# A decoder layer's linear attention: the samples' old states in their own product, their new states in one pass per sequence on 96 rows

## The diff under test

1. The old-state products leave the gate products. A new product `os` comes first in each head: q (32 sample tokens at a time) is the stationary side and a sequence's old state of 256 columns moves, 8 matmuls of 32 output rows each, in a bank of its own. ScalarE copies the bank to `old_out`, and in the `o` stage four fp32 matmuls of 32 columns against cut columns of the identity (`own_rows`) turn each sequence's own rows and add them.
2. In `kvs` the rows are now 96: keys high, keys low, keys high again of 32 tokens, against v high, v high, v low. One matmul makes the state of one sequence. The keys and the mask are held in two groups of 4 sequences.
3. The scores `a` are made as 64x64 blocks on the diagonal and taken over with one copy per block row for all heads.

```diff
-               [("o", h, 0), ("o", h, 1), ("g", 2 * h), ("kv", h, 0), ("kv", h, 1), ("g", 2 * h + 1)]
+               [("os", h), ("g", 2 * h), ("kv", h, 0), ("kv", h, 1), ("g", 2 * h + 1), ("o", h, 0), ("o", h, 1)]
...
+        old_out = sq[:, :, 0:2 * 128].rearrange("p v (g n) -> p v g n", g=2)
+        own_rows = ar[:, CONST:CONST + 160].rearrange("p (j k) -> p j k", k=40)[:, :, 0:8]
...
-                    last = mm(o[0:n, h * n:(h + 1) * n], ke[:, h, t0:t0 + n], qe[:, h, t0:t0 + n], start=True, stop=True)
+                    for p0 in range(0, n, C):
+                        at = h * n + p0
+                        last = mm(o[p0:p0 + C, at:at + C], ke[:, h, t0 + p0:t0 + p0 + C], qe[:, h, t0 + p0:t0 + p0 + C],
+                                  start=True, stop=True)
...
-                        mm(outs[vc][:, s0:s0 + L], ss_st[h % 2][:, b, vc * 128:(vc + 1) * 128],
-                           q[:, h, s0:s0 + L], start=b == 0, stop=False, skip_group_check=True)
...
-                weights_times("g", 2 * h, xt, between=old_states(0))
+                o = claim(("os", h))
+                for g in range(2):
+                    for j in range(4):
+                        last = mm(o[32 * j:32 * j + 32, g * DV:(g + 1) * DV], q[:, h, NP + 32 * g:NP + 32 * g + 32],
+                                  ss_st[h % 2][:, 4 * g + j, :], start=True, stop=True)
+                last.then_inc(full(("os", h))[0], 1)
+                weights_times("g", 2 * h, xt)
...
                 pe.wait_ge(sp_ready, 4 * (h + 1))
+                pe.wait_ge(old_ready, h + 1)
...
+                    for g in range(2):
+                        s0 = NP + 32 * g
+                        last = mm(o[:, s0:s0 + 32], old_out[:, vc, g, :], own_rows,
+                                  start=False, stop=g == 1, skip_group_check=True)
                     last.then_inc(full(("o", h, vc))[0], 1)
...
-                        for a in range(2):
-                            last = mm(o[:, half * DV:(half + 1) * DV], klm[:, 2 * i + half, :], v_s[h % 2][:, a, :],
-                                      start=a == 0, stop=a == 1)
+                        last = mm(o[:, half * DV:(half + 1) * DV], klm[0:96, 2 * i + half, :], v_s[h % 2][0:96, i // 2, :],
+                                  start=True, stop=True)
...
-                A(klt[:, t, :] if t < 2 else klt_s[0:NS, :], bank(("kt", t))[0:n, :], ACT.Copy).then_inc(klt_ready, 1)
+                if t < 2:
+                    A(klt[:, t, :], bank(("kt", t))[0:n, :], ACT.Copy).then_inc(klt_ready, 1)
+                    continue
+                for g in range(2):
+                    for p0 in (0, 32):
+                        last = A(klt_s[g][p0:p0 + 32, :], bank(("kt", t))[32 * g:32 * g + 32, :], ACT.Copy)
+                last.then_inc(klt_ready, 1)
...
-                for p0 in (0, NS):
-                    last = A(v_s[h % 2][p0:p0 + NS, 0, :], v[0:NS, 2, h * DV:(h + 1) * DV], ACT.Copy)
+                own = v[0:NS, 2, h * DV:(h + 1) * DV]
+                A(v_s[h % 2][0:NS, :, :], own.unsqueeze(1).broadcast_to([NS, 2, DV]), ACT.Copy)
+                for g in range(2):
+                    last = A(v_s[h % 2][NS:NS + 32, g, :], own[32 * g:32 * g + 32, :], ACT.Copy)
                 last.then_inc(vs_high, 1)
+                act.wait_ge(*full(("os", h)))
+                if h:
+                    act.wait_ge(*full(("rms", h - 1)))
+                A(old_out, bank(("os", h))[:, :].rearrange("p (g v n) -> p v g n", g=2, v=2), ACT.Copy).then_inc(old_ready, 1)
...
-            V.tensor_tensor(klt_s[NS:, :], bank(("kt", 2))[0:NS, :], klt_s[0:NS, :], ALU.subtract).then_inc(kls_ready, 1)
+            V.tensor_copy(group_mask, cst("bmask", p=96))
+            for g in range(2):
+                rows = slice(32 * g, 32 * g + 32)
+                last = V.tensor_tensor(klt_s[g][NS:NS + 32, :], bank(("kt", 2))[rows, :], klt_s[g][rows, :], ALU.subtract)
+            last.then_inc(kls_ready, 1)
...
-                V.tensor_tensor(klm, klt_s[:, h * 128:(h + 1) * 128].unsqueeze(1).broadcast_to([128, B, DK]),
-                                cst("bmask").unsqueeze(2).broadcast_to([128, B, DK]), ALU.mult)\
-                    .then_inc(klm_ready, 1)
+                for g in range(2):
+                    last = V.tensor_tensor(klm[0:96, 4 * g:4 * g + 4, :],
+                                           klt_s[g][0:96, h * 128:(h + 1) * 128].unsqueeze(1).broadcast_to([96, 4, DK]),
+                                           group_mask.unsqueeze(2).broadcast_to([96, 4, DK]), ALU.mult)
+                last.then_inc(klm_ready, 1)
```

More of the change, by code:

```diff
@@ L96 @@
 for _name, _n in (("ident", 128), ("ones", 128), ("pmask", 128), ("smask", 64), ("upto", 128),
-                  ("iota64", 64), ("iota32", 32), ("bmask", B), ("rcnt", 64)):
+                  ("iota64", 64), ("iota32", 32), ("bmask", 4), ("rcnt", 64)):
     CST[_name] = (NCST, _n)
@@ L118, in constants @@
     put("iota32", np.arange(32))
-    put("bmask", p[:, None] % NS // L == np.arange(B))
+    put("bmask", p[:, None] % 32 // L == np.arange(4))
     t = np.arange(16)
@@ L249, in build @@
         o_parts = (reg_r(VR, 8 * NT, 8), reg_r(OT, 8 * NT, 8))
+        group_mask = ar_r[0:96, CONST + CST["bmask"][0]:CONST + CST["bmask"][0] + 4]
         pg = (reg_r(QR, 4 * NT, 4), reg_r(KLT, 4 * NT, 4))
@@ L272, in build @@
         klm = reg_r(KR, B * DK, B)
-        klt_s = ar_r[:, KLT + 1024:KLT + 1536]
+        klt_s = (ar_r[:, KLT + 1024:KLT + 1536],
+                 ring_r[:, XLOW:XLOW + 2, :].rearrange("p s n -> p (s n)")[:, KC * NT + 1024:KC * NT + 1536])
         v_s = [ring_r[:, XLOW:XLOW + 2, :].rearrange("p s n -> p (s n)")[:, KC * NT + 512 * i:KC * NT + 512 * (i + 1)]
@@ L395, in build @@
         sq_ready = sem("sq_ready")
+        old_ready = sem("old_ready")
         ot_ready = sem("ot_ready")
@@ L775, in split, with weights_times @@
                 pe.wait_ge(split_ready, 2 * n + half)
-            def weights_times(kind, i, rhs, chunks=KC, per_unit=2, between=None):
+            def weights_times(kind, i, rhs, chunks=KC, per_unit=2):
                 n = UNIT_NO[(kind, i // per_unit)]
@@ L784, in weights_times @@
                 for c in range(chunks):
-                    if between is not None:
-                        between(c)
                     for a, b in THREE:
@@ L894, in _ @@
             for h in range(HEADS):
-                outs = [claim(("o", h, vc)) for vc in range(2)]
                 pe.wait_ge(ss_in[h], 16)
-                def old_states(vc):
-                    def one(b):
-                        s0 = NP + b * L
-                        mm(outs[vc][:, s0:s0 + L], ss_st[h % 2][:, b, vc * 128:(vc + 1) * 128],
-                           q[:, h, s0:s0 + L], start=b == 0, stop=False, skip_group_check=True)
-                    return one
-                weights_times("g", 2 * h, xt, between=old_states(0))
+                o = claim(("os", h))
[5 more added lines that the diff above has]
+                weights_times("g", 2 * h, xt)
                 if h == 0:
@@ L908, in _ @@
                     pe.wait_ge(v_ready, 1)
-                for half in range(2):
-                    o = claim(("kv", h, half))
-                    for c2 in range(2):
+                pair = [claim(("kv", h, half)) for half in range(2)]
+                for c2 in range(2):
+                    for half in range(2):
                         p0 = half * C
-                        last = mm(o[:, c2 * DV:(c2 + 1) * DV], klt[p0:p0 + C, c2, h * 128:(h + 1) * 128],
+                        last = mm(pair[half][:, c2 * DV:(c2 + 1) * DV], klt[p0:p0 + C, c2, h * 128:(h + 1) * 128],
                                   v[p0:p0 + C, c2, h * DV:(h + 1) * DV], start=True, stop=True)
-                    last.then_inc(full(("kv", h, half))[0], 1)
-                weights_times("g", 2 * h + 1, xt, between=old_states(1))
+                        if c2 == 1:
+                            last.then_inc(full(("kv", h, half))[0], 1)
+                weights_times("g", 2 * h + 1, xt)
                 if h == 0:
@@ L919, in _ @@
                 pe.wait_ge(sp_ready, 4 * (h + 1))
+                pe.wait_ge(old_ready, h + 1)
                 for vc in range(2):
-                    o = outs[vc]
+                    o = claim(("o", h, vc))
                     f0 = h * DV + vc * 128
@@ L924, in _ @@
                         mm(o[:, t0:t0 + n], v[0:n, t, f0:f0 + 128], at_[0:n, t, h * n:(h + 1) * n],
-                           start=False, stop=False, skip_group_check=True)
+                           start=t == 0, stop=False, skip_group_check=True)
                     for c in range(1, NP // C):
-                        last = mm(o[:, c * C:(c + 1) * C], sp_st[:, h % 2, c - 1, vc * 128:(vc + 1) * 128],
-                                  q[:, h, c * C:(c + 1) * C], start=False, stop=c == NP // C - 1,
-                                  skip_group_check=True)
```

(36 more changed lines are left out.)

## The computation

```python
NP, B, L = 256, 8, 8        # 256 prompt tokens; 8 sequences of 8 sample tokens
HEADS, DK, DV, C = 4, 128, 256, 64

def step(s, inp):            # per chunk: C = 64 prompt tokens, or the L = 8 of a sample sequence
    qc, kc, vc, gc = inp
    b = jnp.cumsum(gc, axis=1)
    b_ref = b[:, C // 2:C // 2 + 1]
    a = jnp.einsum('bihd,bjhd->bhij', qc * jnp.exp(b - b_ref), kc * jnp.exp(b_ref - b))
    a = jnp.where(mask, a, 0.0)
    o = (jnp.einsum('bhij,bjhv->bihv', a, vc)
         + jnp.einsum('bihd,bhdv->bihv', qc * jnp.exp(b), s))      # old state times q
    b_last = b[:, -1]
    s = (jnp.exp(b_last)[..., None] * s
         + jnp.einsum('bjhd,bjhv->bhdv', kc * jnp.exp(b_last[:, None] - b), vc))   # new state
    return s, o
```

## The kernel as it stood

| what | us |
|---|---|
| time, median of 3 runs (1243.13 to 1243.66) | 1243.22 |
| the profiled execution's own span | 1241.7 |
| PE busy | 1164.8 (94%) |
| DVE busy | 468.8 (38%) |
| ACT busy | 253.6 (20%) |
| DVE L1847 (keys masked, 128x1024 to fp32r), one | 1.22 |
| ACT L1486 (high part of v, 64x256), one | 0.41 |
| PE L788, 48 matmuls of 320 columns (two gate products), in the chain | 7.05 |

### Profiler output for the unedited kernel

The page is one execution under the profiler, slowest core; times in us unless marked ns, Lnnn a source line. Parts: engine busy times, 40 slices in busy tenths (PEclk is TensorE's granted clock), DMA queues, the critical chain, the costliest instruction groups (busy, mean ns, idle before and its releaser), DMA issues.

```text
span 1241.7 us, 15101 instructions
## 1 busy us (share of the span) xinstructions
PE 1164.8 (94%) x6229; PEld 641.6 (52%) x6229; DVE 468.8 (38%) x811; ACT 253.6 (20%) x420; POOL 30.0 (2%) x48
## 2 busy tenths in 40 slices
PE   8999999999999998998998979989988989999995
PEld 7999999988444432443343324333433443343332
DVE  4676665665723231323131323222231322332235
ACT  4643434411201111111110111011101110110113
POOL 0000010200000000000000000000000000000001
PEclk9999999999999998999998989999998998999998
DMA  9635544781799999999999999999999999999994
GB/s 371 260 107 208 182 148 155 258 356 68 287 428 413 408 430 429 431 429 433 431 433 432 430 436 429 433 430 433 431 433 432 430 435 430 433 430 426 428 426 191
DMA packets 27242, 453.50 MB, mean 365 GB/s; under 512 B 3341, under 2 KB 3469, under 8 KB 8248
## 3 DMA queue, kind: packets, MB, share of 16 engines
q1 hardware_dynamic: 17424, 271.75, 52.9%
q10 hardware_dynamic: 5840, 167.91, 31.4%
q0 software_dynamic: 3936, 13.25, 3.2%
HBM read 446.70 MB, written 6.31 MB: 365 GB/s over the span
## 4 chain that ended last, share of the span: by engine, by line
PE 66%; DMA 26%; DVE 4%; ACT 1%; issue 1%; SPq 0%; DVEq 0%; ACTq 0%
PE bank L1161 26%; DMA ring<-in_w_gu 20%; PE bank L1187 12%; PE bank L788 12%; PE bank L1211 3%; DMA arena<-in_w_gu 3%; DMA ring<-in_w_last 3%; PE bank L1134 2%; PE bank L845 2%; PE bank L878 1%; DMA arena<-in_w_gk 1%; PE bank L937 1%; PE bank L924 1%; PE bank L1144 1%; PE bank L857 1%
## 5 line engine op out<-in xcount | busy, mean ns | idle before, releaser
L1161 PE MATMUL bank<-ring,arena 128*64 128x512 f32 x1504 | 344.5, 613 | 38.3 <-DMA ring<-in_w_gu 38.3
L1161 PEld LDWEIGHTS bank<-ring,arena 128*64 128x64 f32 x1504 | 111.2, 141 | 248.8 <-issue 218.7
L788 PE MATMUL bank<-arena_r,ring_r 128*128 128x320 f32 x832 | 179.2, 316 | 1.4 <-DVE ring_r L1750 1.4
L1187 PE MATMUL bank<-ring,arena 128*64 128x512 f32 x752 | 171.2, 597 | 0.0
L2162 DVE SCALAR_TENSOR_TENSOR arena_r<-bank,arena,arena_r 64x512 fp32r<-64x512 f32 x62 | 46.5, 750 | 273.2 <-ACT arena_r L1620 272.7
L1161 PE MATMUL bank<-arena 128*64 128x512 f32 x544 | 127.4, 622 | 15.6 <-DMA arena<-in_w_gu 15.6
L788 PEld LDWEIGHTS bank<-arena_r,ring_r 128*128 128x128 f32 x832 | 136.1, 188 | 2.7 <-DVE ring_r L1750 1.6
L2127 DVE COPY arena<-bank 128x512 f32<-128x512 f32 x32 | 22.1, 692 | 275.8 <-PE bank L1161 275.8
L1608 ACT ACTIVATE arena<-bank 128x512 f32<-128x512 f32 x32 | 19.1, 598 | 419.5 <-PE bank L1161 419.5
L1187 PEld LDWEIGHTS bank<-ring,arena 128*64 128x64 f32 x752 | 50.5, 136 | 92.8 <-issue 89.9
L1161 PEld LDWEIGHTS bank<-arena 128*64 128x64 f32 x544 | 38.8, 143 | 93.2 <-issue 76.1
(11 more groups left out here) (309 smaller groups left out, 965.4 us busy)
## 6 DMA issues: line engine op xcount, KB each, us to landing
ring<-in_w_gu SPq DMA_DIRECT2D x24, 4096.0 KB, 23.5
ring<-in_w_down ACTq DMA_DIRECT2D x15, 4096.0 KB, 24.2
ring<-in_w_gu ACTq DMA_DIRECT2D x15, 4096.0 KB, 32.5
ring<-in_w_gu SPq DMA_DIRECT2D x16, 2048.0 KB, 13.5
ring<-in_w_mix SPq DMA_DIRECT2D x31, 1024.0 KB, 5.2
arena<-in_w_gu SPq DMA_DIRECT2D x7, 4096.0 KB, 23.4
ring<-in_w_down SPq DMA_DIRECT2D x11, 2048.0 KB, 28.8
arena<-in_w_gu SPq DMA_DIRECT2D x10, 2048.0 KB, 11.9
```

What stands on the lines that cost most here:

```text
L788: last = mm(o[:, 0:NT], w[a][:, c, f0:f0 + 128], rhs[b][:, c, :], start=c == 0 and a + b == 0, stop=c == chunks - 1 and a == 1)
L1161: last = mm(ex[i][side * CAP:(side + 1) * CAP, :], xgt[:, 2 * j + c, block * CAP:(block + 1) * CAP], w[:, c, i * D + side * 512:i * D + (s ...
L1187: last = mm(ex[4][side * CAP:(side + 1) * CAP, :], actt[:, 4 * j + c, :], w[:, c, side * 512:(side + 1) * 512], start=j == 0 and c == 0, s ...
```

## A guess before measuring

It took the ScalarE/VectorE chain to `o` and the matmuls behind `o`'s start as the bound; first head +0.6, four heads x 0.1 and three masks x 0.17 gave about +1.5 us: 1244.7 us, range 1241.5 to 1247.3.

## Measured

New time over old: 1.0141, so slower.

The changed kernel takes 1261.24 us (median of 4 runs, 1260.39 to 1262.05) against 1243.44 us before (4 runs): a ratio of 1.0141, 95% interval 1.0129 to 1.0154. It is 17.8 us slower. The profiled executions differ by 1260.2 - 1241.7 = 18.5 us. Of all executions told of here, only one was in a slow state (of the kernel with the 96-row part alone: 1460.25 us, with a granted clock of 0.75 over its span), and the ratios leave it out.

The account below looks back on a forecast made before the run.

Parts of the forecast that it names:

- two paths end together at the outputs of each head: From the second head on, TensorE's matmuls and the 13.1 us ScalarE/VectorE chain after the last gate product both end at `o`.
- +0.17 us for masking the samples' keys in two passes instead of one: Chain ahead of `o`, each head: two passes of 512 columns at about 0.69 us each, against 1.22 for one.
- 2.4 forecast: Ahead of `o`: without old-state matmuls (roughly 3.6 us) but with `os` (1 to 1.5), TensorE arrives some 2.4 us earlier per head.
- The step that failed: Ahead of `o`: some 2.4 us saved per head becomes TensorE's wait, since the ScalarE/VectorE chain gets no shorter.
- The forecast's sum of +1.5 us: Four-head loop: first head +0.6, four heads x 0.1, three masks x 0.17, passed on to the kernel's end.
- forecast +4.4: Outputs behind `o`'s start, over four heads: eight identity-product records of about 0.135 to 0.148 us, +1.1 us a head.
- forecast -4.2: New states, over four heads: halving `kvs` drops eight records of 0.134 us, about -1.05 us a head.
- the 1 to 1.5 forecast: Ahead of `o` in each head: the new product `os` should take 1 to 1.5 us of TensorE's time.
- 0.6 us later as forecast: First head: three more key copies (3 x 0.56) and one subtraction (0.69) push VectorE's states to about 89.7, against `o` at 89.13.
- The strongest other way named: Head loop: VectorE's chain gives way, each head keeps its 2.4 us, near 1235 us; faster by over 0.2% given 0.13.
- One sign: Ahead of `o`: 2.4 us saved per head becomes TensorE's wait, while behind `o`'s start every matmul counts.

Follow-up runs that it names:

- the 96-row part alone: Kernel before with only the samples' new states changed: keys and values stacked on 96 rows, one matmul a sequence; median of nine 1241.57 us, ratio 0.9994.
- two runs here: Changed kernel with 10 throwaway matmuls ahead of each wait (loops written out), 1255.48 us; kernel before without its 64 old-state matmuls, 1257.99 us.

## Review

### Why the prediction was wrong

It forecast 1244.7 us (1241.5 to 1247.3), no change; measured were 1261.24 us, 17.8 us above before.

- That two paths end together at the outputs of each head, and that relieving TensorE ahead of them only makes it wait, was right. The chain from the last gate product to the outputs was 13.1 us before and 13.3 us after, as forecast with +0.17 us for masking the samples' keys in two passes instead of one. TensorE idled 2.8 us ahead of the outputs (2.4 forecast), 3.4 us in the first head, where 0.2 us or nothing had stood.
- **The step that failed** is the one that took this wait as free: "So the time saved ahead of `o` becomes TensorE's wait", and behind it every matmul priced as in the kernel before. The main cause of the measured outcome is that this idle lets TensorE's clock fall from 2.4 to 1.2 GHz in every head, on the very stretch that is on the path. With 20 throwaway matmuls in each wait and nothing else changed, the clock stayed at 1.00 and the kernel took 1243.85 us instead of 1262.42. With the kernel before merely relieved of its 64 old-state matmuls, it took 1257.99 us instead of the 1243.96 of the kernel before.
- What the half clock cost, summed over four heads, in the changed kernel against the one with the throwaway matmuls: the outputs 27.6 against 17.3 us, the new states 7.5 against 4.1, the two gate products behind them 33.3 against 28.0. That is 19.0 us of the 19.2 by which the two loops' ends differ.
- The forecast's sum of +1.5 us, all it saw, was of the right kind and somewhat high. At full clock (with the throwaway matmuls) the four heads' outputs took 17.3 us against 14.0 before (+3.3, forecast +4.4: the eight records of a head against the identity took 0.84 us, not 1.1), the new states 4.1 against 7.9 (-3.8, forecast -4.2). Its loop ends 0.2 us after the loop before, and its time is the same within 0.1%. The product of old states took 1.00 us a head, at the low end of the 1 to 1.5 forecast.
- That the first head's outputs started 0.6 us later as forecast, at 89.72 us against 89.13, is in part luck. In two other runs of the changed kernel (loops over the experts written out, without and with throwaway matmuls) they started at 88.91 and 89.07. A term was left out as well: the scores made as 64x64 blocks took 1.61 us of TensorE's time in place of 2.56.
- The strongest other way named was a gain; that a wait could cost more than its own length was not among the ways considered.

One sign was in the forecast itself: it put 2.4 us of new idle in front of the one stretch in each head that nothing overlaps. What such idle does to the clock the trace of the kernel before could not show, since its clock is 1.00 through the whole loop. On the clock, the Trainium skill, "TensorE: Matmul & The Clock Gate", section "What's actually happening", says: "the default state is throttled, and activity releases the throttle." The trace of the changed kernel agrees in part: the clock was 1.00 where the engine had been fed and 0.50 at or behind each wait, but it then stayed at 0.50 for 7 to 13 us with the engine busy. The Trainium skill, "TensorE: Matmul & The Clock Gate", section "HAM oscillation — how this bites in real kernels", tells of a loop whose wait makes the engine start slow again on every pass; here the clock fell in four heads of four, though in three of them the outputs ran at full speed for the first 1 to 2.5 us. The waits in that example of the Trainium skill are longer than the 1.33 to 1.42 us that were enough in two runs here, and the measurement decides.

### What to carry to other kernels

Before taking matmuls out from ahead of a wait, ask what TensorE does in the time won: if another engine's chain sets the end of the wait, the saving is nothing, and if the idle grows (here 1.33 us was enough in one head of three, and 2.8 us in all), the clock falls and the matmuls behind it, which are on the path, run at half speed. Work set between others that seems wasteful (here 64 narrow matmuls among the gate products) may be what holds the clock; shorten the other engine's chain first, or move real work into the wait (neither was tried here; the matmuls that filled the wait were thrown away). When matmuls of one form have two durations in a trace, read the granted clock in short windows before looking for contention.

### What the runs showed of the hardware

- The low clock lasts far longer than the idle that brought it. In the first head of the kernel after, 3.39 us of idle were followed by 0.50 from about 90 to 103 us, with TensorE busy throughout (2.00 of 2.00 us in each window); in the second, 2.78 us of idle by 0.50 from about 124 to 134 us; in the third, the shortest, 2.79 us by 0.50 from about 154 to 161 us. The idle ahead of the four heads' outputs is 3.39 + 2.78 + 2.79 + 2.79 = 11.75 us and cost nothing by itself: with throwaway matmuls in its place the loop ended 0.2 us after that of the kernel before. With the idle it ended 19.4 us after it.
- The clock need not fall during the idle. In the kernel after, the second head's outputs ran for about 2 us at full speed (the first six records in 1.07 us, the next six in 0.81) before it fell; in the kernel before without its old-state matmuls, the window from 87 to 89 us, at and behind the wait, still shows 1.00 and the next one 0.54.
- At half the clock the matmuls of this stage took a little less than twice as long: the new-state matmuls went from 1.02 to 1.87 us for eight, the outputs' fp32 records from 0.81 to 1.47 for six.
- Narrow products, each into its own 32 output rows, are cheap. The 16 fp32 records of 32 output rows and 256 columns took 1.00 us, 0.063 each, where fp32 records of full width and 256 columns, further on in the same kernel (64 in 14.01 us), take 0.219. The Trainium skill, "TensorEngine Tiling (Array Packing)", section "Theoretical Speedup", puts such a split at up to four times; the trace shows 3.5.
